# Re-ordering low parts, rotations and residuals, and moving the rotary swap copies to the sync engine's queue

## The chip, the cores and the metric

One core of a Trainium2 chip runs the program. The core has a matmul engine (TensorE, PE; its weight loads are listed as PEld), a vector engine (VectorE, DVE), an engine for activation functions (ScalarE, ACT), a general engine (GpSimd, POOL) and a sync engine (SyncE, SP), which here only issues transfers. Each engine runs its own instructions in order; engines wait for each other by semaphores. Transfers (DMAs) are issued from the queue of SP or POOL and are carried by 16 DMA engines. The metric is the device time of one execution, in microseconds: the lower the better.

## The reference

One step of a two-layer decoder, float32, for 256 prompt tokens and 8 sample tokens, which are handled side by side as 264 columns. A layer computes, on the same input h:

```python
z = x @ p['w_in']                       # q, kv6, gates, gla q/k/v, merge gates
k_win   = rope(kv6[:, :, 4], pos)       # rotary embedding of two of the six K/V rows
kv_rows = jnp.stack([kv6[:, :, 0], kv6[:, :, 1], rope(kv6[:, :, 2], pos), kv6[:, :, 3]], axis=2)
q_rot   = rope(q, pos)                  # and of the queries
...                                     # sparse attention and gated linear attention
h = layer_norm(alpha * h + merged @ w_out)
h = layer_norm(alpha * h + relu(h @ w1) ** 2 @ w2)

def rope(x, pos):
    x1, x2 = x[..., :half], x[..., half:]
    return concatenate([x1 * cos - x2 * sin, x2 * cos + x1 * sin], axis=-1)
```

The rotation pairs each feature with the one half a head (32 features) away.

## The kernel before

Activations lie feature by feature: a chunk is 128 features (partitions) by 264 tokens. A weight tile is 1024 x 256, 1 MB; it gives two output chunks. Each matmul is made in three passes on operands that are split in a high and a low part: high by high, high by low, low by high (lines 735 to 737, and 751 to 753 where the two chunks of a tile are done as a pair). For each tile ACT makes the high part (`split_hi`, line 1230) and DVE subtracts it to get the low part (`split_lo`, line 1656), each in two halves of four rows; PE waits for both halves of the low part. For the tiles of the gates and merge gates this is done chunk by chunk (`split_gate_hi`, line 1319; `split_gate_lo`, line 1728).

SP loads the 61 tiles of a layer into a ring of four buffers (`load`, line 477). The load of a tile waits until PE has used the tile four places earlier, so tiles go out one by one in the order of the code. Behind the four tiles `T_GLA` stand the rows of the key cache (`cached`, lines 494 to 497).

The order of the work is written out by hand for each engine. A layer begins with the queries (tiles `T_Q`, two tiles, four chunks), then K/V (`T_KV`, three tiles, six chunks kv0 to kv5), the first gate chunk, a small projection (line 712), the transposes of K/V rows (`rows_tr`), and three more gate chunks. In layer 1 the query tiles and the first K/V tile run while the second norm of layer 0 is made: the queries use the values before the norm, which DVE (`raw_z`) and ACT (`q_out`) correct afterwards.

The rotation (`rotated`, line 1740) is three DVE instructions on a chunk; the first reads a copy of the chunk in which the halves of each head are swapped. POOL issues these copies for four query chunks and for the chunks kv2 and kv4, four copies for each chunk, 24 in a layer (lines 605 to 614), each batch when its chunk has been taken out of the accumulator. In layer 0 DVE rotates two query chunks before the low part of the second K/V tile. In layer 1 it rotates four query chunks before the low part of the first gate chunk. All K/V transposes wait for all six rotations; each copy out of a transpose (`token_rows`, line 1755) comes after the last rotation on DVE.

A norm (`norm`, lines 1557 and 2148) makes sums over the chunks on PE, the mean and its square on ACT, the variance on DVE, the inverse root on ACT, and then scales the eight chunks one after the other. Between the variance and the scaling DVE makes the whole low part of the tile `T_M1 + 1` (behind the first norm) or `T_Q + 1` of the next layer (behind the second). ACT makes the high part of that tile before it reads the mean. After the second norm of layer 0 ACT adds the bias to all eight chunks of the residual (`shifted`, line 1595), and then goes on to the high part of the second K/V tile.

Ahead of each norm `residual` adds a chunk to the stream; ACT then squares it (`square`) and makes its high part (`raw_hi`), and DVE the low part of the same chunk (`raw_lo`).

Of the kernel before, what the change touches and what calls it, by code (L numbers as in the profile page):

```python
# [16 lines left out]
ACT = mybir.ActivationFunctionType  # L17
# [82 lines left out]
LINKS = (227, 34)  # L100


def build(nc, A, O):
# [35 lines left out]
    t_plan = (["q2", "q3", "vec"] + [f"kvt{i}" for i in range(6)]  # L139
# [8 lines left out]
    with ExitStack() as ctx:  # L148
# [215 lines left out]
        q_rot = Steps(sem("q_rot"), 6)  # L364
        q_mul = Steps(sem("q_mul"), 6)
        swap_in = [Steps(sem(f"swap_in{i}"), 64) for i in range(6)]
# [90 lines left out]
        def _(sp):  # L457
# [5 lines left out]
            for l in range(LAYERS):  # L463
# [99 lines left out]
        def _(pool):  # L563
# [16 lines left out]
            for l in range(LAYERS):  # L580
# [24 lines left out]

                for i in range(6):
                    src = qT[:, i, :] if i < 4 else kvT[:, 2 * (i - 3), :]
                    if i < 4:
                        pool.wait_ge(q_in.sem, q_in.at(l, i + 1))
                    else:  # L610
                        pool.wait_ge(acc.done, acc.emptied(l, f"kv{2 * (i - 3)}"))
# [63 lines left out]
        def _(pe):  # L675
# [20 lines left out]
            for l in range(LAYERS):  # L696
# [132 lines left out]
                for i in range(3):  # L829
                    rows_tr(2 * i)  # L830
                    rows_tr(2 * i + 1)
                    if i < 2:
                        gate_chunk(1 + i)
# [381 lines left out]
        def _(act):  # L1215
# [60 lines left out]
            for l in range(LAYERS):  # L1276
# [55 lines left out]

                if l == 0:
# [257 lines left out]
                def shifted(i, vb, c):  # L1591

                    lo = h_lo_d if i == 0 else x_lo_d
                    act.wait_ge(lo.sem, lo.at(l + i, c + 1))
                    A_(hT[:, c, :], hT[:, c, :], ACT.Identity, bias=lv[:, vb + c:vb + c + 1]).then_inc(h_ready.sem, 1)


                for i in range(8):
                    if i % 2 == 1 and i < 7:
                        split_hi(l, T_OUT + i // 2 + 2)  # L1600
                    square(0, i)
                    raw_hi(0, i)
                split_hi(l, T_M1 + 1)
# [8 lines left out]
                for i in range(4, 32):  # L1612
# [9 lines left out]
                    if 6 <= i < 6 + KD:  # L1622
                        shifted(0, V_L1B, i - 6)
                act.wait_ge(hid_lo_d.sem, hid_lo_d.at(l, 28))
                for t in range(16):
                    if t % 4 == 3:
                        for i in range(t // 2 - 1, t // 2 + 1):
                            square(1, i)
                            if l + 1 < LAYERS:
                                raw_hi(1, i)  # L1630
                    if t < 14:
                        split_hi(l, T_M2 + t + 2)
                    elif l + 1 < LAYERS:
                        split_hi(l + 1, t - 14)
# [9 lines left out]
        def _(dve):  # L1644
# [65 lines left out]
            for l in range(LAYERS):  # L1710
# [29 lines left out]
                def rotated(i, n):  # L1740
# [552 lines left out]
```

## Time and profile before

| | |
|---|---|
| median of 3 runs | 1019.47 us (1019.08 to 1019.83) |
| the profiled execution | 1022.85 us, of it the span of its instructions 1020.8 us |
| PE busy | 932.5 us, 91% of the span |
| PEld busy | 865.1 us, 85% |
| DVE busy | 684.9 us, 67% |
| ACT busy | 498.4 us, 49% |
| POOL busy | 164.1 us, 16% |
| mean granted clock of TensorE | 0.976 of full speed |

Times in the profile are microseconds from the start of the span. In a timeline, a row has its start, its length, engine, line and operation, what is written and read, and the count of instructions merged into it; in brackets stands how long the engine was idle before it, and what ended that. The arrow in a list of waits points from the one that waited to the one that let it go on. Granted clock 1.00 is the level of 2.4 GHz, 0.50 that of 1.2 GHz; a value between is a mean over both. The tile names are the program's: `BIG` holds queries, K/V and their swapped copies, `wlo` and `whi` are low and high parts, `acc`, `o`, `tr` and `sc` are accumulators.

### The profile page before, as it was taken

The page shows a single profiled execution, that of the slowest core. Times are in us where ns is not written, and L with a number is a line of the kernel's source. Part 1 is how long each engine was busy: PE and PEld are TensorE (multiplying, and loading weights), DVE is VectorE, ACT ScalarE, POOL GpSimd, SP SyncE. Part 2 cuts the span into 40 slices and gives each one's busy share as a digit, 9 for nine tenths or more (in the row PEclk, how much of TensorE's full clock was granted, in tenths as well). Part 3 has the DMA queues.
Part 4 walks back from the last instruction along what each step waited for, and adds up shares of the span by engine and source line. Part 5 has one row for each costly group of instructions (what it writes and reads, how often), then busy time and mean ns, then how long its engine had stood idle before and what let it go on. Part 6 is the DMA issues. An engine that isn't in the chain of part 4 may idle for free.

```text
span 1020.8 us, 18754 instructions
## 1 busy us (share of the span) xinstructions
PE 932.5 (91%) x7523; PEld 865.1 (85%) x7523; DVE 684.9 (67%) x1304; ACT 498.4 (49%) x993; POOL 164.1 (16%) x250
## 2 busy tenths in 40 slices
PE   4899798988899999999987989999889989999996
PEld 4887687877798999999986877878769989999995
DVE  5557667777678887555575766876868788764444
ACT  5332335455555776443462232555546468654342
POOL 5320820000113000001234153200010500000110
PEclk9999998999999999999998999999999999999998
DMA  9797761233345556555788594322334545655531
GB/s 237 204 247 182 187 206 42 85 83 77 95 165 165 164 168 190 182 174 198 166 217 207 154 238 152 100 83 83 83 89 148 161 146 169 193 176 180 192 125 43
DMA packets 161016, 157.11 MB, mean 154 GB/s; under 512 B 22050, under 2 KB 155522, under 8 KB 160866
## 3 DMA queue, kind: packets, MB, share of 16 engines
q1 hardware_dynamic: 156194, 143.46, 48.5%
q0 software_dynamic: 4736, 12.46, 4.4%
q8 instruction: 60, 0.98, 0.4%
q14 instruction: 26, 0.21, 0.1%
HBM read 149.21 MB, written 9.24 MB: 155 GB/s over the span
## 4 chain that ended last, share of the span: by engine, by line
PE 65%; DVE 22%; ACT 5%; issue 3%; DMA 3%; SPq 1%; POOL 0%; DVEq 0%; ACTq 0%
PE acc L735 16%; PE acc L736 15%; PE acc L737 15%; DVE wlo L1656 5%; PE sc L882 3%; PE acc L712 2%; PE tr L681 2%; DVE wlo L1728 2%; DVE st L1913 1%; DMA PS<-in_cache_win_kv 1%; ACT whi L1230 1%; PE sc L927 1%; DMA BIG<-BIG 1%; DVE big_parts L2184 1%; DVE BIG L1815 1%
## 5 line engine op out<-in xcount | busy, mean ns | idle before, releaser
L1656 DVE TENSOR_TENSOR wlo<-wt,whi 128x1024 fp32r<-128x1024 f32 x176 | 212.9, 1247 | 85.0 <-ACT whi L1230 83.3
L1230 ACT ACTIVATE whi<-wt 128x1024 fp32r<-128x1024 f32 x176 | 176.7, 1047 | 83.6 <-PE acc L737 73.1
L735 PE MATMUL acc<-big_parts,whi 128*128 128x264 f32 x704 | 201.0, 285 | 1.7 <-DVE hT L2146 0.8
L736 PE MATMUL acc<-big_parts,whi 128*128 128x264 f32 x704 | 199.6, 284 | 0.0
L737 PE MATMUL acc<-big_parts,wlo 128*128 128x264 f32 x704 | 199.4, 283 | 0.0
L737 PE MATMUL acc<-x_parts,wlo 128*128 128x264 f32 x528 | 155.2, 294 | 0.0
L735 PEld LDWEIGHTS acc<-big_parts,whi 128*128 128x128 f32 x704 | 132.6, 188 | 3.7 <-issue 2.2
L736 PEld LDWEIGHTS acc<-big_parts,whi 128*128 128x128 f32 x704 | 132.6, 188 | 0.1
L737 PEld LDWEIGHTS acc<-big_parts,wlo 128*128 128x128 f32 x704 | 132.0, 188 | 0.0
L735 PE MATMUL acc<-x_parts,h_parts 128*128 128x264 f32 x352 | 108.9, 309 | 10.9 <-DVE wlo L1728 10.9
L735 PE MATMUL acc<-h_parts,whi 128*128 128x264 f32 x416 | 118.2, 284 | 0.4 <-ACT onT L1287 0.4
L736 PE MATMUL acc<-h_parts,whi 128*128 128x264 f32 x416 | 117.9, 283 | 0.0
L737 PE MATMUL acc<-h_parts,wlo 128*128 128x264 f32 x416 | 117.8, 283 | 0.0
L737 PEld LDWEIGHTS acc<-x_parts,wlo 128*128 128x128 f32 x528 | 105.0, 199 | 0.0
L736 PE MATMUL acc<-x_parts,h_parts 128*128 128x264 f32 x352 | 104.2, 296 | 0.0
L735 PEld LDWEIGHTS acc<-x_parts,h_parts 128*128 128x128 f32 x352 | 71.0, 202 | 13.4 <-DVE wlo L1728 12.1
L735 PEld LDWEIGHTS acc<-h_parts,whi 128*128 128x128 f32 x416 | 78.3, 188 | 0.8 <-issue 0.8
L736 PEld LDWEIGHTS acc<-h_parts,whi 128*128 128x128 f32 x416 | 78.4, 188 | 0.0
L737 PEld LDWEIGHTS acc<-h_parts,wlo 128*128 128x128 f32 x416 | 78.0, 187 | 0.0
L1728 DVE TENSOR_TENSOR wlo<-wt,h_parts 128x1024 fp32r<-128x1024 f32 x40 | 50.0, 1253 | 33.4 <-ACT h_parts L1319 33.3
L736 PEld LDWEIGHTS acc<-x_parts,h_parts 128*128 128x128 f32 x352 | 71.0, 202 | 0.1
L1287 ACT ACTIVATE BIG<-acc 128x264 f32<-128x264 f32 x60 | 23.3, 389 | 97.4 <-PE acc L737 87.7
(396 smaller groups left out, 1863.8 us busy)
## 6 DMA issues: line engine op xcount, KB each, us to landing
wt<-in_mlp_w SPq DMA_DIRECT2D x64, 1024.0 KB, 5.3
wt<-in_w_in SPq DMA_DIRECT2D x34, 1024.0 KB, 6.6
wt<-in_w_out SPq DMA_DIRECT2D x8, 1024.0 KB, 5.4
BIG<-in_cache_nsa_kv SPq DMA_DIRECT2D x24, 256.0 KB, 5.1
wt<-in_w_in SPq DMA_DIRECT2D x16, 256.0 KB, 4.8
wt<-in_w_nsa_up SPq DMA_DIRECT2D x16, 256.0 KB, 4.0
wt<-in_w_gla_up SPq DMA_DIRECT2D x8, 512.0 KB, 5.1
out_win_kv_sample<-in_cache_win_kv POOLq DMA_DIRECT2D x2, 2040.0 KB, 13.3
```

The lines of the kernel that those rows point to most:

```text
L681: return nc.tensor.transpose(out, in_, cst[p0:p0 + np_, C_ID + p0:C_ID + p0 + np_])
L712: ins = mm(bank[0:m, 0:NT], w(k, n), mv(k), start=(first and k == 0), stop=(last and k == kn - 1))
L735: mm(bank[:, 0:NT], w[0](k0 + k, n), hi(k0 + k), start=(first and k == 0), stop=False)
L736: mm(bank[:, 0:NT], w[0](k0 + k, n), lo(k0 + k), start=False, stop=False)
L737: ins = mm(bank[:, 0:NT], w[1](k0 + k, n), hi(k0 + k), start=False, stop=(last and k == kn - 1))
L882: mm(b[:, 0:270], wk, rows, start=(lp == 0), stop=(lp == 15))
L927: ins = mm(bs[g][:, 256 * br:256 * br + 128 * (t + 1)], qR[64 * g:64 * g + 64, c, 128 * t:128 * t + 128], kvT[64 * g:64 * g + 64, 2 + 2 * ...
L1230: A_(whi[hi_buf(t)][:, 4 * a:4 * a + 4, :], wt[slot_of(l, t)][:, 1024 * a:1024 * a + 1024].rearrange("p (k n) -> p k n", k=4), ACT.Copy).t ...
L1287: A_(dst, acc.bank(name)[0:m, 0:NT], func, **kw).then_inc(acc.done, 1)
L1656: V.tensor_tensor(wlo[slot_of(l, t)][:, 4 * a:4 * a + 4, :], wt[slot_of(l, t)][:, 1024 * a:1024 * a + 1024].rearrange("p (k n) -> p k n", ...
L1728: V.tensor_tensor(wlo[slot_of(l, t)][:, :, cols], wt[slot_of(l, t)][:, :].rearrange("p (k n) -> p k n", k=KD)[:, :, cols], gate_hi(e), ALU ...
L1815: ins = V.tensor_copy(cmpT[64 * r:64 * r + 64, :, g, s, :].rearrange("p j (e c) -> p j e c", e=8), b[64 * g:64 * g + 64, :].rearrange("p ( ...
```

## The change

- SP issues the swap copies, in four batches of four copies, 16 in a layer: query chunks 0 and 1 together, 2 and 3 together, kv2, kv4. They stand between the loads of the four tiles `T_GLA`.
- In layer 0 DVE makes the low part of the second K/V tile before the first rotations. In layer 1 it makes the low part of the first gate chunk before all rotations, and rotates kv2 third.
- The K/V transposes wait only for the rotation that they need, and the even ones (four rows with kv2) go ahead of the odd ones (with kv4).
- In the norms the tile of before is made in two halves: one before the engine waits for the sums, one at the old place. This holds on ACT and on DVE.
- The bias of the residual (`shifted`) in layer 1 is added two chunks at a time between the evacuations of K/V chunks.
- `raw_hi` comes before `square`; `raw_lo` of a chunk comes after the next chunk's `residual`.

```diff
+ROWS_AT = (0, 2, 4, 1, 3, 5)
@@ sync engine
+                def swap(n):
+                    if n < 2:
+                        sp.wait_ge(q_in.sem, q_in.at(l, 2 * n + 2))
+                        dst, src = qS[:, 2 * n:2 * n + 2, :], qT[:, 2 * n:2 * n + 2, :]
+                    else:
+                        sp.wait_ge(acc.done, acc.emptied(l, f"kv{2 * n - 2}"))
+                        dst, src = qS[:, n + 2, :], kvT[:, 2 * n - 2, :]
+                    for h in range(2):
+                        a, b = 64 * h, 64 * h + 32
+                        sp.dma_start(dst[a:a + 32], src[b:b + 32]).then_inc(swap_in[n].sem, 16)
+                        sp.dma_start(dst[b:b + 32], src[a:a + 32]).then_inc(swap_in[n].sem, 16)
                 for i in range(4):
                     cols(T_GLA + i, w_in, OFF_GQ + i * 256)
+                    for n in (((0, 1), (), (2,), (3,)), ((), (0,), (2, 1), (3,)))[l][i]:
+                        swap(n)
@@ GpSimd
-                for i in range(6):
-                    src = qT[:, i, :] if i < 4 else kvT[:, 2 * (i - 3), :]
...
-                    for h in range(2):
-                        pool.dma_start(qS[64 * h:64 * h + 32, i, :], src[64 * h + 32:64 * h + 64, :]).then_inc(swap_in[i].sem, 16)
-                        pool.dma_start(qS[64 * h + 32:64 * h + 64, i, :], src[64 * h:64 * h + 32, :]).then_inc(swap_in[i].sem, 16)
@@ TensorE
+                    wait(q_rot.sem, q_rot.at(l, rotated_at[l].index(4 + i % 2) + 1))
                     if i == 0:
-                        wait(q_rot.sem, q_rot.at(l, 6))
...
+                for n, i in enumerate(ROWS_AT):
+                    rows_tr(i)
+                    if n in (1, 3):
+                        gate_chunk(1 + n // 2)
@@ ScalarE, K/V stage and norm
+                    if l > 0 and i in (0, 2, 4):
+                        for c in ((0, 1), (2, 3), (4, 5, 6, 7))[i // 2]:
+                            shifted(x_lo_d, l, V_L2B, c)
...
+                    ahead = (l, T_M1 + 1) if i == 0 else (l + 1, T_Q + 1) if l + 1 < LAYERS else None
+                    if ahead:
+                        split_hi(*ahead, (0,))
                     act.wait_ge(sc.ready, sc.filled(l, f"ln{i + 1}m"))
...
+                    if ahead:
+                        split_hi(*ahead, (1,))
...
-                        for c in range(KD):
-                            shifted(1, vb, c)
@@ VectorE
                 if l == 0:
                     split_lo(l, T_Q + 2)
+                    split_lo(l, T_Q + 3)
                     dve.wait_ge(tables_in, 16)
+                    rotated(0); rotated(1)
+                    split_lo(l, T_Q + 4)
+                    rotated(2); rotated(3)
+                    split_gate_lo(0); rotated(4); split_gate_lo(1); vectors(); rotated(5)
+                else:
+                    split_lo(l, T_Q + 3); raw_z(l, 1, 0); raw_z(l, 1, 1)
+                    split_lo(l, T_Q + 4); raw_z(l, 1, 2); raw_z(l, 1, 3)
+                    split_gate_lo(0)
+                    rotated(0); rotated(1); rotated(4)
+                    split_gate_lo(1)
+                    rotated(2); rotated(3); vectors(); rotated(5)
...
+                    if ahead:
+                        split_lo(*ahead, (0,))
                     dve.wait_ge(sc.ready, sc.filled(l, f"ln{i + 1}v"))
...
-                    if i == 0:
-                        split_lo(l, T_M1 + 1)
-                    elif l + 1 < LAYERS:
-                        split_lo(l + 1, T_Q + 1)
+                    if ahead:
+                        split_lo(*ahead, (1,))
```

Several calls that stand on lines of their own are put on one line here.

## Rows read from the trace of the kernel before

**Rows 1.** PE's waits: who waited for whom: us in total, times, longest.

```profile
PE acc L735 <- DVE wlo L1728: 10.9, 5, 6.3
...
PE acc L735 <- DVE wlo L1656: 6.4, 6, 3.4
```

**Rows 2.** Timeline of PE: the first matmul behind each wait.

```profile
42.94 0.39 PE L735 MATMUL acc<-x_parts,whi 128*128 128x264 f32 x1 [3.41 <-DVE wlo L1656]
...
327.23 0.39 PE L751 MATMUL tr<-big_parts,whi 128*128 128x266 f32 x1 [1.02 <-DVE wlo L1656]
...
334.72 0.39 PE L751 MATMUL acc<-h_parts,whi 128*128 128x264 f32 x1 [1.33 <-DVE wlo L1656]
...
524.87 0.39 PE L751 MATMUL acc<-x_parts,whi 128*128 128x264 f32 x1 [1.31 <-DVE wlo L1656]
...
533.33 0.39 PE L735 MATMUL acc<-x_parts,whi 128*128 128x264 f32 x1 [2.38 <-DVE wlo L1656]
...
551.58 0.59 PE L735 MATMUL acc<-x_parts,h_parts 128*128 128x264 f32 x1 [6.31 <-DVE wlo L1728]
...
573.52 0.39 PE L735 MATMUL acc<-x_parts,h_parts 128*128 128x264 f32 x1 [1.47 <-DVE wlo L1728]
```

**Rows 3.** Windows: length, busy us of PE, PEld, DVE, ACT, POOL; clock, DMA, GB/s.

```profile
44.00:48.00 4.00, 4.00 (x23) 4.00 (x23) 3.66 (x8) 0.31 (x1) 0.00 (x0) 0.60 0.01 4
...
532.00:536.00 4.00, 2.67 (x22) 2.67 (x23) 2.99 (x7) 1.92 (x5) 1.00 (x2) 1.00 0.86 262
...
551.00:556.00 5.00, 4.42 (x21) 4.42 (x21) 4.30 (x9) 0.00 (x0) 0.00 (x0) 0.52 1.08 235
```

**Rows 4.** Timeline of DVE in layer 0's K/V stage.

```profile
37.03 0.43 DVE L1744 TENSOR_TENSOR BIG<-BIG,cst 128x264 f32<-128x264 f32 x1 [5.62 <-DMA BIG<-BIG]
...
40.53 4.63 DVE L1656 TENSOR_TENSOR wlo<-wt,whi 128x1024 fp32r<-128x1024 f32 x4
```

**Rows 5.** Timeline of ACT in layer 0's K/V stage.

```profile
34.33 2.01 ACT L1230 ACTIVATE whi<-wt 128x1024 fp32r<-128x1024 f32 x2 [0.18 <-ACT BIG L1326]
...
47.69 0.39 ACT L1287 ACTIVATE BIG<-acc 128x264 f32<-128x264 f32 x1 [5.85 <-PE acc L737]
...
50.59 0.39 ACT L1287 ACTIVATE BIG<-acc 128x264 f32<-128x264 f32 x1 [2.51 <-PE acc L737]
```

**Rows 6.** Timeline of DVE in layer 1's K/V stage.

```profile
547.50 0.43 DVE L1744 TENSOR_TENSOR BIG<-BIG,cst 128x264 f32<-128x264 f32 x1 [4.76 <-DMA BIG<-BIG]
...
550.30 1.23 DVE L1728 TENSOR_TENSOR wlo<-wt,h_parts 128x1024 fp32r<-128x1024 f32 x1
```

**Rows 7.** Timeline of SP's queue, behind layer 0's K/V tiles.

```profile
33.76 0.37 SPq L477 DMA_DIRECT2D wt<-in_w_in  x1
...
59.74 0.62 SPq L496 DMA_DIRECT2D PS<-in_cache_win_kv  x1
...
68.10 1.95 SPq L497 DMA_DIRECT2D Vs<-in_cache_win_kv  x1
```

**Rows 8.** DMA issues of 27:30, 50:52 and 56:57: count, KB, us to landing.

```profile
wt<-in_w_in SPq DMA_DIRECT2D x1, 1024.0 KB, 8.3
...
wt<-in_w_in SPq DMA_DIRECT2D x1, 1024.0 KB, 5.3
...
BIG<-BIG POOLq DMA_DIRECT2D x1, 33.0 KB, 1.7
```

**Rows 9.** Chain that ended last: start us, us, what; the small projection.

```profile
59.37 3.70 PE acc L712 x16
```

**Rows 10.** Timeline of DVE in layer 0's first norm.

```profile
322.98 0.43 DVE L2152 SCALAR_TENSOR_TENSOR onT<-sc,onT 128x264 f32<-128x264 f32 x1 [1.75 <-ACT onT L1559]
...
324.83 2.35 DVE L1656 TENSOR_TENSOR wlo<-wt,whi 128x1024 fp32r<-128x1024 f32 x2
```

**Rows 11.** Timeline of ACT at the start of layer 1.

```profile
526.59 3.35 ACT L1595 ACTIVATE hT<-hT,lv 128x264 f32<-128x264 f32 x8
...
545.53 1.05 ACT L1319 ACTIVATE h_parts<-wt 128x1024 fp32r<-128x1024 f32 x1
```

More of the change, by code:

```diff
@@ L138, in build @@
                 + [f"m1_{i}" for i in range(4, 32)] + [f"m2_{i}" for i in range(8)])
-    t_plan = (["q2", "q3", "vec"] + [f"kvt{i}" for i in range(6)]
+    t_plan = (["q2", "q3", "vec"] + [f"kvt{i}" for i in ROWS_AT]
               + sum([[f"pairs{s}", f"keys{s}"] for s in range(NS)], []) + [f"glt{i}" for i in range(6)] + ["gate", "kcmp"] + [f"vcmp{i}" for i in range(3)]
@@ L364, in build @@
         q_rot = Steps(sem("q_rot"), 6)
+        rotated_at = [(0, 1, 2, 3, 4, 5), (0, 1, 4, 2, 3, 5)]
         q_mul = Steps(sem("q_mul"), 6)
-        swap_in = [Steps(sem(f"swap_in{i}"), 64) for i in range(6)]
+        swap_in = [Steps(sem(f"swap_in{i}"), 64) for i in range(4)]
         gla_silu = Steps(sem("gla_silu"), 1)
@@ L1331, in q_out, with shifted @@
                         raw_out(1, i, qT[:, i, :], ACT.Identity).then_inc(q_in.sem, 1)
+                def shifted(lo, ln, vb, c):
+                    act.wait_ge(lo.sem, lo.at(ln, c + 1))
+                    A_(hT[:, c, :], hT[:, c, :], ACT.Identity, bias=lv[:, vb + c:vb + c + 1]).then_inc(h_ready.sem, 1)
                 if l == 0:
@@ L1587, in norm @@
                         raw_cols(l + 1, 1, 3)
-                        for c in range(KD):
-                            shifted(1, vb, c)
[L1591 to L1595, printed above, removed]
                 for i in range(8):
@@ L1622, in _ @@
                     if 6 <= i < 6 + KD:
[L1623 removed]
+                        shifted(h_lo_d, l, V_L1B, i - 6)
                 act.wait_ge(hid_lo_d.sem, hid_lo_d.at(l, 28))
@@ L1627, in _ @@
                         for i in range(t // 2 - 1, t // 2 + 1):
-                            square(1, i)
                             if l + 1 < LAYERS:
                                 raw_hi(1, i)
+                            square(1, i)
                     if t < 14:
                         split_hi(l, T_M2 + t + 2)
-                    elif l + 1 < LAYERS:
-                        split_hi(l + 1, t - 14)
+                    elif t == 14 and l + 1 < LAYERS:
+                        split_hi(l + 1, T_Q)
                 norm(1, V_L2B)
@@ L1739, in _, with rotated @@
                 cos, sin = cst[:, C_COS:C_COS + NT], cst[:, C_SIN:C_SIN + NT]
-                def rotated(i, n):
+                def rotated(i):
                     src, dst = (qT[:, i, :], qR[:, i, :]) if i < 4 else (kvT[:, 2 * (i - 3), :],) * 2
-                    dve.wait_ge(swap_in[i].sem, swap_in[i].at(l, 64))
+                    n = rotated_at[l].index(i) + 1
+                    batch = swap_in[i // 2 if i < 4 else i - 2]
+                    dve.wait_ge(batch.sem, batch.at(l, 64))
                     link(V.tensor_tensor(tmpA[:, :], qS[:, i, :], sin, ALU.mult))
@@ L1755, in token_rows, with vectors @@
                     V.tensor_copy(dst[0:m, g, 512 * a:512 * a + n], b[0:m, 0:n]).then_inc(tb.done, 1)
+                def vectors():
+                    b = tr_in("vec")
+                    dve.wait_ge(h_ready.sem, h_ready.at(l, 8))
+                    V.tensor_copy(lv[:, :], b[:, 0:V_N]).then_inc(tb.done, 1)
                 if l == 0:
                     split_lo(l, T_Q + 2)
+                    split_lo(l, T_Q + 3)
                     dve.wait_ge(tables_in, 16)
-                    rotated(0, 1)
@@ L1761, in _ @@
-                    rotated(1, 2)
-                split_lo(l, T_Q + 3)
-                if l > 0:
+                    rotated(0)
+                    rotated(1)
+                    split_lo(l, T_Q + 4)
+                    rotated(2)
+                    rotated(3)
+                    split_gate_lo(0)
+                    rotated(4)
+                    split_gate_lo(1)
+                    vectors()
+                    rotated(5)
+                else:
+                    split_lo(l, T_Q + 3)
@@ L1778, in _ @@
-                dve.wait_ge(h_ready.sem, h_ready.at(l, 8))
-                V.tensor_copy(lv[:, :], b[:, 0:V_N]).then_inc(tb.done, 1)
-                rotated(5, 6)
+                    split_gate_lo(0)
+                    rotated(0)
+                    rotated(1)
+                    rotated(4)
+                    split_gate_lo(1)
+                    rotated(2)
+                    rotated(3)
+                    vectors()
+                    rotated(5)
                 dve.wait_ge(stored, l * (16 * STORES))
-                for i in range(6):
+                for n, i in enumerate(ROWS_AT):
@@ L2148, in norm @@
                 def norm(i, vg, vb, first):
+                    ahead = (l, T_M1 + 1) if i == 0 else (l + 1, T_Q + 1) if l + 1 < LAYERS else None
+                    if ahead:
+                        split_lo(*ahead, (0,))
                     dve.wait_ge(sc.ready, sc.filled(l, f"ln{i + 1}v"))
@@ L2222, in _ @@
                             residual(1, i)
-                            if l + 1 < LAYERS:
-                                raw_lo(1, i)
+                            if l + 1 < LAYERS and i >= 1:
+                                raw_lo(1, i - 1)
                     if t < 14:
```

34 lines of the change are left out of this document (9 added, 25 removed).

## The prediction, made before the changed kernel was run

> **What bounds the kernel now.** I read the page's busy shares first: TensorE (PE) is busy 91% of the span, so the end moves only where PE stands still or runs at its lower clock. The waits of PE come next. Two of them belong to the low parts of weights, which VectorE (DVE) makes: 10.9 us before the gate chunks (line 1728) and 6.4 us before whole tiles (line 1656) [rows 1]. The timeline of PE says where: 3.41 us at 42.94 (third K/V chunk, layer 0), 2.38 us at 533.33 (the same, layer 1), 6.31 us at 551.58 (first gate chunk, layer 1), 1.02 and 1.33 us at 327 and 335 (the two tiles behind the first norm), 1.31 us at 524.87 (the tile behind the second norm), 1.47 us at 573.52 [rows 2]. The clock by windows shows a second price. After the two longest stalls the granted clock is 0.60 and 0.52 of full speed for some 4 us, so much of those matmuls ran at 1.2 GHz; around the 2.38 us stall it stayed at 1.00 [rows 3].
>
> Why DVE is late is seen on its own timeline. In layer 0 it sits 5.62 us on a rotary swap copy at 37.03, does two rotations, and only at 40.53 turns to the low parts that PE has lacked since 39.53 [rows 2, 4]; ScalarE (ACT) had begun the high parts of that tile at 34.33 [rows 5]. In layer 1 it sits 4.76 us on a swap copy at 547.50, rotates twice more, and starts the low part of the first gate chunk at 550.30 [rows 6].
>
> **The change, part by part**, on the times of the profiled execution (span 1020.8 us, 1022.85 us in all).
>
> *Layer 0, rotation behind the next tile.* DVE now makes the low parts of the second K/V tile before it waits for a copy. ACT has them ready as high parts from 34.33 on at 2.01 us a tile [rows 5]; DVE needs about 2.3 us a tile (four halves in 4.63 us [rows 4]), so the tile is complete near 37.8, before PE asks at 39.5. The stall of 3.41 us goes. With it goes the slow clock behind it: the chunk begun at 42.94 is taken out at 47.69, 4.75 us later, the next one 2.90 us after that [rows 2, 5]; 1.85 us of it is clock. Late next is the third K/V tile. PE asks for it two chunks on, at 39.5 + 2 x 2.9 = 45.3, and now two rotations stand before it on DVE. A rotation is about 1.4 us (two rotations and a wait of 0.7 lie between 37.03 and 40.53 [rows 4]).
>
> These hang on the copies. They are now on the sync engine (SP), behind the weight tile issued at 33.76 [rows 7]. Four copies stand for two chunks (sixteen per layer in place of 24). The trace has no such copy on SP. Its issue lies between 0.37 us (a tile) and 1.95 us (the slowest of the cache rows); I take the ordinary small transfer's 0.62 us, nearest in size [rows 7]. So the first four are out at 34.1 + 4 x 0.62 = 36.6 and all eight at 39.1, before the next tile's turn at 39.5. Landing lies between 1.7 us after issue, the row of a copy with little beside it, and the landing of the tile ahead [rows 8]. I take the tile's, since the copies beside tiles kept DVE waiting 5.62 us [rows 4]: 33.76 + 5.3 = 39.1 from an ordinary tile, 42.1 from the slowest one of 8.3 us [rows 8]. From 39.3: two rotations to 42.1, low parts to 44.5, before 45.3. Cost nothing, with 0.8 us in hand; from 42.1 the tile is complete at 47.3 and PE stands 2.0 us. Gain 3.41 + 1.85 = 5.2 us, of which 2.0 are at risk.
>
> The Trainium skill speaks against this move: "DMA: Bandwidth & Descriptors", section "Queues, rings and completion order", says that an engine takes the descriptors of one ring in order and takes turns between rings. By it POOL's copies could slip between a tile's packets, and SP's cannot. By that rule the copies land with the tile and the gain is 5.2 to 3.2 us; by the row of a lone copy they land at 38.3 and it is 5.2 us.
>
> The K chunks' copies of layer 0 stand behind the last two tiles, which go out when PE has filled the fourth and the sixth chunk, at 45.3 and 51.1: with 5.3 us each they land at 50.6 and 56.4, and the rotations end near 52 and 58. The transposes that want them come after a gate chunk of 2.9 and the small projection of 3.70 us [rows 9], at 57.7, and the even ones, which need only the first rotation, now go first. Cost nothing; with that cover gone it is the delay itself.
>
> *Both first norms.* DVE has half a low-part tile less between variance and scaling. Before, the whole tile (2.35 us at 324.83) stood there [rows 10]. Now one half is done while DVE waits for the sums, in which it idled 1.75 us before 322.98 [rows 10], and the squared mean comes earlier, as ACT has half a tile less ahead of it. The path shortens by 1.2 us and perhaps 0.2 for the earlier mean: 1.4. Of PE's two waits the 1.02 us goes and the 1.33 us shrinks to about 1.0. Gain 1.4 us, and layer 1 repeats it: 2.8 us.
>
> *Second norm, layer 0 to 1.* The same halving moves the tile for which PE waited 1.31 us [rows 2] forward; I take 1.1 of the 1.2 us, as the last residual's square now comes after its high part. The eight shifting copies of the residual, 3.35 us in a row on ACT at 526.59 [rows 11], leave the place before the high parts of the second K/V tile. That tile is then complete before PE wants it, and the 2.38 us wait goes. In its place PE waits about 0.4 us for ACT to empty the first K/V chunk (0.39 us [rows 5]), as both chunks of the pair end together. Net 2.0 us.
>
> *Layer 1, first gate chunk.* Its low part now comes before all rotations. On PE the first pair of chunks ends at 533.33 - 2.38 - 1.1 = 529.85; with the 0.4 the third starts at 530.25, and four chunks of 2.9 later, at 541.85, the gate chunk is asked for. On ACT the gate's high part stands behind the fourth chunk, full at 536.05. Before that ACT has three evacuations (0.39), one tile (2.0), three query outputs and four shifts (0.42 each, the outputs taken alike), 6.1 us from 529.85; the third output waits for DVE's products behind the third tile's low parts, about 536.2. So the fourth chunk is out near 537.6, the high part (1.05 us [rows 11]) near 539.0, the low part (1.23 [rows 6]) at 540.3, with 1.5 us in hand. The 6.31 us goes. The slow clock goes with it: 5.0 us at a granted 0.52 [rows 3] do the work of about 2.9, one chunk [rows 5], so 2.1 us. Late next are the rotations: transposes start at 541.85 + 2.9 + 3.7 = 548.5, and the K chunk that the first of them need is third in the new order, two chunks' rotations (2.8) and its own (1.4) behind 540.3, near 544.5. Gain 8.4 us.
>
> *SP's queue.* In layer 1 SP waits for query chunks between tiles; behind it stand the next tile and the cache rows. The first wait ends with the second query output, near 534.5, before the next tile's own at 536.05. The last four copies delay the cache rows by 4 x 0.62 = 2.5 us; between the last chunk, 541.85, and the rows' first use lie four gate chunks and the small projection, some 15 us, as before. Cost nothing; without this cover 2.5 us a layer. *POOL* loses its copies; its stores wait for the same transposes as before. *Residuals*: the low part of one chunk is made after the next residual; no wait of PE hangs on it. *The wait at 573.52* follows from copies behind the last transposed rows, which are shorter now: 0.25 us per layer, 0.5.
>
> Sum: 5.2 + 2.8 + 1.1 + 2.0 + 8.4 + 0.5 = 20.0 us. 1022.85 becomes 1002.9; the median of the three runs is 3.4 below the profiled one, and the same difference on it gives 1019.47 - 20.0 = 999.5.
>
> **The rivals.**
> *A, copies late behind the tile.* For it: tiles landed after 8.3 us while other traffic ran, just before this place [rows 8]. Against: from 33.76 on a tile has fewer copies beside it than before. Ring order, the page's rule above, is what would do it. Price 2.0 us, and 1.8 more if the stall costs the clock: 1001.5 to 1003.3.
> *B, ACT takes DVE's place in layer 1.* Between the K/V chunks ACT now has six evacuations, eight shifts, four query outputs, two tiles and two gate chunks, nearly 14 us in a stage of 16. For it: it must empty the fourth chunk before the sixth starts at 538.95, and I have it out at 538. Against: nothing else waits there. If DVE's query products come 2.5 us later, PE waits 3 to 5 us in all: 1002.5 to 1004.5.
> *C, slower: SP's issue.* If every copy holds SP as long as the slowest cache row, 1.95 us [rows 7], eight of them run from 34.1 to 49.7. The first four land at 43.6, so the third K/V tile comes 3.6 us late, and the clock falls (1.8). The last copy is out at 49.7 + 8 x 1.95 + two tiles = 66.2, and the transposes of 57.7 come through 10 us late: 15.4 us against the forecast. In layer 1 the four pairs of waits and copies end near 566, 21 us later than in the forecast, of which 5 us of cover remain: 16. That is 999.5 + 31 = 1031. It decides from about 1.5 us a copy; one row in the trace is that long, the others are 0.6.
> *D, the waits only move.* If the next late thing (cache rows, or the copies behind 573) holds the same point of time, nothing is gained in the two K/V stages, only 4 us in the norms: 1015.5. Against: the cache rows wait for PE's own steps, so they move along.
>
> **How the numbers follow.** Forecast 0.55 (998 to 1001.5); A 0.14; B 0.17; more than forecast, if the waits near 573 and their layer-0 twin shrink further, 0.05 (996); C 0.04; D 0.03; no change 0.02. The range 996 to 1006 holds the forecast, A and B. About 0.2% (2 us) is what a measurement can tell from no change: faster 0.94, same 0.02, slower 0.04.
>
> **What would show it.** Right: no idle of PE before layer 0's third K/V chunk and layer 1's first gate chunk and a granted clock of 1.00 behind both; about 0.4 us of idle before layer 1's third chunk; one wait, not two, behind each first norm. Wrong: a stall before the fifth K/V chunk of layer 0 with a swap copy behind it (A), PE waiting for ACT's evacuations (B), SP issues above 1 us (C). The forecast fails altogether if the first transposed cache rows start at their old times.

## The result, and the profile after

The changed kernel takes 995.84 us (median of 4 runs, 995.61 to 998.91), the kernel before 1019.65 us beside it (4 runs, 1019.08 to 1024.13): a ratio of 0.976, 95% interval 0.973 to 0.980. The gain between medians is 23.8 us. 20.0 were forecast; the time is 3.7 us under the forecast and 0.16 us under the low end of the range. A second set of five runs gave 997.83 us against 1021.44, ratio 0.977 (0.975 to 0.979), so the gain holds, while executions of one kernel lie up to 7 us apart (1009.24 to 1016.6 in experiment 6). The profiled execution took 995.61 us.

First the page's busy shares after; PE was busy 932.5 us of 1020.8 before.

```profile
span 993.7 us, 18747 instructions
...
PE 925.0 (93%) x7523; PEld 860.8 (87%) x7523; DVE 676.1 (68%) x1304; ACT 498.7 (50%) x993; POOL 139.1 (14%) x202
```

PE's waits for low parts after, against 10.9 and 6.4 us [rows 1]: 11.7 us of the gain stand in these two rows.

```profile
PE acc L742 <- DVE wlo L1738: 4.2, 4, 1.3
...
PE acc L742 <- DVE wlo L1666: 1.4, 5, 0.7
```

Then where they are on PE's timeline, in the order of [rows 2]. Of its seven places three are empty now: layer 0's third K/V chunk, the place of 327.23, and the first gate chunk of layer 1 (here 530.30, with no bracket). The third K/V chunk of layer 1 waits 0.22 us for ACT in place of 2.38 for DVE. One wait is new, 0.72 us at 45.68 before the fifth K/V chunk of layer 0; the one at 71.54 is the twin of 550.91 in layer 0 and was 1.58 us.

```profile
45.68 0.39 PE L742 MATMUL acc<-x_parts,whi 128*128 128x264 f32 x1 [0.72 <-DVE wlo L1666]
...
71.54 0.39 PE L742 MATMUL acc<-x_parts,h_parts 128*128 128x264 f32 x1 [1.34 <-DVE wlo L1738]
...
323.38 0.39 PE L758 MATMUL acc<-h_parts,whi 128*128 128x264 f32 x1 [0.47 <-DVE wlo L1666]
...
512.31 0.39 PE L758 MATMUL acc<-x_parts,whi 128*128 128x264 f32 x1 [0.54 <-DVE wlo L1666]
...
518.60 0.36 PE L742 MATMUL acc<-x_parts,whi 128*128 128x264 f32 x1 [0.22 <-ACT BIG L1293]
...
530.30 0.37 PE L742 MATMUL acc<-x_parts,h_parts 128*128 128x264 f32 x1
...
550.91 0.39 PE L742 MATMUL acc<-x_parts,h_parts 128*128 128x264 f32 x1 [1.33 <-DVE wlo L1738]
```

The clock in windows at the places of [rows 3] (the seventh figure behind the length): 1.00 where 0.60 and 0.52 stood.

```profile
44.00:48.00 4.00, 3.28 (x27) 3.07 (x27) 3.83 (x8) 1.34 (x2) 0.00 (x0) 1.00 0.48 128
...
530.00:535.00 5.00, 5.00 (x37) 4.21 (x36) 3.40 (x7) 2.67 (x4) 0.00 (x0) 1.00 0.74 189
```

DVE in layer 0 [rows 4] has its low parts first, then waits 3.03 us for a copy, does two rotations in 2.82 us and makes the next tile's low parts, done 2.3 us later. That is 0.72 us after PE asked for them.

```profile
35.06 2.36 DVE L1666 TENSOR_TENSOR wlo<-wt,whi 128x1024 fp32r<-128x1024 f32 x2 [4.03 <-ACT whi L1236]
40.45 0.43 DVE L1756 TENSOR_TENSOR BIG<-BIG,cst 128x264 f32<-128x264 f32 x1 [3.03 <-DMA BIG<-BIG]
...
43.27 2.36 DVE L1666 TENSOR_TENSOR wlo<-wt,whi 128x1024 fp32r<-128x1024 f32 x2
```

SP's queue [rows 7]: the tile, then eight copies of 0.58 to 0.64 us each, the next tile behind them. (In layer 1 one of the sixteen issues took 1.37 us, at 526.14.)

```profile
33.40 0.37 SPq L479 DMA_DIRECT2D wt<-in_w_in  x1
33.81 0.64 SPq L527 DMA_DIRECT2D BIG<-BIG  x1
...
35.75 0.60 SPq L528 DMA_DIRECT2D BIG<-BIG  x1
...
38.29 0.59 SPq L528 DMA_DIRECT2D BIG<-BIG  x1
39.20 6.17 SPq L479 DMA_DIRECT2D wt<-in_w_in  x2
```

And DVE in layer 1 [rows 6]: the first gate chunk's low part is done 2.3 us before PE uses it at 530.30.

```profile
526.81 1.22 DVE L1738 TENSOR_TENSOR wlo<-wt,h_parts 128x1024 fp32r<-128x1024 f32 x1 [1.75 <-ACT h_parts L1325]
527.95 0.43 DVE L1756 TENSOR_TENSOR BIG<-BIG,cst 128x264 f32<-128x264 f32 x1
```

To see which stage gave what, I took the time between two matmuls that both kernels have (starts on PE's timeline, profiled executions):

| stage on PE | before | after | gain | forecast |
|---|---|---|---|---|
| layer 0: first query matmul to fifth gate chunk | 57.09 | 52.62 | 4.47 | 5.45 |
| layer 0: third output chunk to seventh hidden chunk (first norm) | 41.89 | 38.15 | 3.74 | 1.4 |
| from there to layer 1's third K/V chunk (second norm) | 192.32 | 188.85 | 3.47 | 3.1 |
| layer 1: third K/V chunk to fifth gate chunk | 40.19 | 32.31 | 7.88 | 8.65 |
| layer 1: first norm, as above | 41.89 | 38.09 | 3.80 | 1.4 |
| layers 0 and 1: fifth gate chunk to the end of the cache rows | 48.47, 48.17 | 45.88, 47.68 | 3.08 | 0 |

(The 0.5 us of the wait at 573.52 are shared between the two gate stages. The first norm's stage is the one that expectations below call the stage "from the last output transposes to the third hidden tile's first chunk".) The first five rows make 23.36 us, close to the 23.8 of the medians. The last row is most of what the profiled executions differ by (27.2 us) beyond that. In the second profiles of both kernels (experiments 8 and 9) its two stages take 49.22 and 46.46 us before, 46.37 and 46.39 us after; single values of one kernel lie up to 1.7 us apart, so it stays open whether part of the 3 us belongs to the change. So the surplus over the forecast is in the first norms: 7.54 us for 2.8.

Where it comes from is on DVE's timeline during the output projection. Before, it did residual, wait of 0.90 us for ACT's high part, low part, next residual; the last residual ran at 319.42, 20.30 us after PE began this stage at 299.12.

```profile
306.07 0.93 DVE L2184 SCALAR_TENSOR_TENSOR big_parts<-hT,lv,big_parts 128x264 fp32r<-128x264 f32 x1 [0.90 <-ACT big_parts L1296]
306.92 0.42 DVE L2146 SCALAR_TENSOR_TENSOR hT<-hT,acc 128x264 f32<-128x264 f32 x1
307.26 2.91 DVE L1656 TENSOR_TENSOR wlo<-wt,whi 128x1024 fp32r<-128x1024 f32 x2
...
319.42 0.42 DVE L2146 SCALAR_TENSOR_TENSOR hT<-hT,acc 128x264 f32<-128x264 f32 x1
```

After, DVE waits for PE and not for ACT, and the last residual runs 17.78 us after the stage's start at 291.60.

```profile
303.55 0.43 DVE L2170 SCALAR_TENSOR_TENSOR hT<-hT,acc 128x264 f32<-128x264 f32 x1 [1.25 <-PE acc L744]
...
304.64 2.58 DVE L1666 TENSOR_TENSOR wlo<-wt,whi 128x1024 fp32r<-128x1024 f32 x2 [0.26 <-ACT whi L1236]
...
309.38 0.43 DVE L2170 SCALAR_TENSOR_TENSOR hT<-hT,acc 128x264 f32<-128x264 f32 x1 [1.25 <-PE acc L744]
```

Read as a period: from one odd residual to the next, DVE took 6.26 us before (306.92 to 313.18) and 5.83 after (303.55 to 309.38); PE needs 5.8 for the two chunks. DVE was the slower of the two, and the norm, which can begin only with the last residual, got what these delays added up to: it came 2.52 us later behind the stage's start.

### The profile page after: what moved, and what is told of

Read it like the earlier page. It is cut to its first block, busy times and chain, and to the rows that moved or that the text cites. A ratio compares the mean times of both kernels' runs of the same rounds, so it can differ in the third digit from the quotient of the medians.

```text
span 993.7 us, 18747 instructions
## 1 busy us (share of the span) xinstructions
PE 925.0 (93%) x7523; PEld 860.8 (87%) x7523; DVE 676.1 (68%) x1304; ACT 498.7 (50%) x993; POOL 139.1 (14%) x202
## 4 chain that ended last, share of the span: by engine, by line
PE 70%; DVE 18%; ACT 4%; issue 3%; DMA 2%; SPq 2%; DVEq 0%; ACTq 0%
PE acc L742 17%; PE acc L743 17%; PE acc L744 16%; PE sc L888 3%; DVE wlo L1666 2%; PE acc L719 2%; PE tr L688 2%; DVE wlo L1738 2%; DVE st L1937 1%; PE sc L933 1%; PE acc L758 1%; DVE BIG L1839 1%; PE acc L760 1%; PE acc L759 1%; DMA BIG<-BIG 1%
## 5 line engine op out<-in xcount | busy, mean ns | idle before, releaser
L1666 DVE TENSOR_TENSOR wlo<-wt,whi 128x1024 fp32r<-128x1024 f32 x176 | 209.6, 1227 | 94.1 <-ACT whi L1236 92.7
L744 PEld LDWEIGHTS acc<-x_parts,wlo 128*128 128x128 f32 x528 | 103.0, 195 | 0.0
```

The lines of the kernel that those rows point to most:

```text
L744: ins = mm(bank[:, 0:NT], w[1](k0 + k, n), hi(k0 + k), start=False, stop=(last and k == kn - 1))
L1666: V.tensor_tensor(wlo[slot_of(l, t)][:, 4 * a:4 * a + 4, :], wt[slot_of(l, t)][:, 1024 * a:1024 * a + 1024].rearrange("p (k n) -> p k n", ...
```

## The experiments

Each edit is to the changed kernel, but for the third, which adds one part to the kernel before. Gains inside a norm are too small for the medians, so the stage times of the table decide there.

**1. The residual order undone** (five runs).

```diff
-                    raw_hi(0, i)
                     square(0, i)
+                    raw_hi(0, i)
...
-                    if i >= 1:
-                        raw_lo(0, i - 1)
...
-                raw_lo(0, KD - 1)
+                    raw_lo(0, i)
```

(The same for residual 1.)

> The changed kernel with the old order around the residual: squares before high parts on ACT, the low part of a chunk right behind its own residual on DVE. Theory 1 (the residual order was worth some 2.4 us at each first norm, which the prediction priced at nothing): 995.8 + 5 = about 1001 us, and PE again waits for the residual before the third and fifth output chunk (0.3 us each) and for POOL's sums at the norm. Theory 2 (all that the norms gained comes from making the low part in two halves): 996 us, no such waits.

Measured: 1000.55 us, ratio 0.979 (0.977 to 0.982); each first norm 40.61 us, 2.46 and 2.52 more than in the changed kernel. PE's timeline has three waits back in the list, of which the prediction had looked at the last alone:

```profile
303.66 0.36 PE L742 MATMUL acc<-big_parts,whi 128*128 128x264 f32 x1 [0.17 <-DVE hT L2170]
...
310.75 1.32 PE L776 MATMUL sc<-onT,cst 128*128 128x264 f32 x4 [0.28 <-POOL onT L674]
...
325.52 0.39 PE L758 MATMUL acc<-h_parts,whi 128*128 128x264 f32 x1 [1.31 <-DVE wlo L1666]
```

PE waits for the residual to empty a bank, for POOL's sums of the residuals, and longer for the low part behind the norm. Added up by starts of matmuls: up to the seventh output chunk 0.70 us more (the bank waits before the fifth and the seventh chunk; the one before the fifth is not in the list, but 0.40 us lie there from matmul to matmul, from 297.00, where 0.12 is usual); before the sums 0.45; the sums themselves 0.46 (2.05 in place of 1.59); the low part 0.84. That is 2.45 of the 2.46 us. The order was worth 5 us in both layers, and the first theory held; only the bank waits stand one pair of chunks later than it had them.

At the second norm the same order was worth nothing: the stage with it takes 188.84 us here and 188.85 in the changed kernel. In the kernel before DVE has the 0.90 us waits there too, but a pair of residuals comes only with every fourth tile, and between the pairs DVE idles for ACT (up to 3.44 us), so it has the time:

```profile
504.77 2.36 DVE L1656 TENSOR_TENSOR wlo<-wt,whi 128x1024 fp32r<-128x1024 f32 x2 [3.44 <-ACT whi L1230]
...
508.37 0.93 DVE L2184 SCALAR_TENSOR_TENSOR h_parts<-hT,lv,h_parts 128x264 fp32r<-128x264 f32 x1 [0.90 <-ACT h_parts L1296]
```

**2. The tile behind each norm whole again** (five runs).

```diff
-                        split_lo(*ahead, (0,))
...
-                        split_lo(*ahead, (1,))
+                        split_lo(*ahead)
```

(The same with `split_hi` on ACT.)

> The changed kernel with the tile in the norms made whole again (high part before the mean on ACT, low part between variance and scaling on DVE). Theory 1: 1.2 to 1.4 us at each of three norms, 995.8 + 4 = about 1000 us. Theory 2 (the halves made the whole gain of 3.8 us at each first norm): 995.8 + 8.5 = about 1004 us.

Measured: 1001.5 us, ratio 0.980 (0.978 to 0.983). First norms 39.36 and 39.40 us: 1.21 and 1.31 more; the stage with the second norm 190.16, 1.31 more. In layer 0 PE waits again for the low part of the tile behind the norm:

```profile
325.49 0.39 PE L758 MATMUL acc<-h_parts,whi 128*128 128x264 f32 x1 [1.30 <-DVE wlo L1664]
```

So the halves gave what I had forecast for them (1.4, 1.4 and 1.1), and the two terms add up to the 3.77 us of the table (mean of 3.74 and 3.80): 2.5 + 1.25.

**3. The kernel before with the residual order alone** (six runs). The diff is that of experiment 1, the other way round.

> The kernel before with one part of the change alone: ScalarE makes the high part of a residual ahead of its square, and VectorE makes the low part after the next residual. Theory 1 (the step priced at nothing is a gain of its own, 2.5 us at each first norm, as its removal from the changed kernel cost 2.46): the stage from the last output transposes to the third hidden tile's first chunk takes 39.4 us in place of 41.9 in both layers, and the time is some 5 us under the kernel before, a ratio near 0.995. Theory 2 (it pays only together with the split tile behind the norm): 41 to 42 us per stage, ratio 0.998 to 1.000.

Measured: 1015.84 us against 1021.44, ratio 0.994 (0.992 to 0.997). First norms 39.39 and 39.36 us in place of 41.89. So it is a gain of its own.

**4 and 5. Each engine's half of that order alone** (one run each): in one ACT makes the square first again, in the other DVE makes the low part directly behind its residual again.

> The changed kernel with ScalarE's half of the residual order undone: the square comes ahead of the high part again, VectorE still makes the low part after the next residual. Theory 1 (the gain of 2.46 us per first norm comes from VectorE no longer sitting on ScalarE's high part): the stage from the last output transposes to the third hidden tile's first chunk stays at 38.1 to 38.6 us. Theory 2 (it comes from ScalarE's order): it goes back to 40.6 us.

> The changed kernel with VectorE's half of the residual order undone: the low part directly behind its own residual, ScalarE still makes the high part ahead of the square. Theory 1 (VectorE's wait for the high part is what counts, and ScalarE's order only shortens it by one instruction): 39 to 40 us for the stage, between 38.1 and 40.6. Theory 2 (ScalarE's order is the cause): 38.1 to 38.3 us.

Measured: with DVE's half alone 38.09 and 38.08 us per first norm, as in the changed kernel (995.18 us in one run); with ACT's half alone 38.89 and 38.91 (998.64 us). DVE's timeline with ACT's half alone: it still waits for the high part, 0.58 us in place of 0.90.

```profile
311.12 0.54 DVE L2209 SCALAR_TENSOR_TENSOR big_parts<-hT,lv,big_parts 128x264 fp32r<-128x264 f32 x1 [0.58 <-ACT big_parts L1302]
```

DVE's half does all of it; ACT's half, which only shortens the wait, brings 1.7 of the 2.5 us by itself, so that the stage is 0.1 us under the range that the first theory gave. Taking the wait away needs only one of the two, the one on the engine that waits.

**6. DVE's old order of rotations and low parts, the copies on SP** (four runs).

```diff
-                    split_lo(l, T_Q + 3)
                     dve.wait_ge(tables_in, 16)
                     rotated(0)
                     rotated(1)
+                    split_lo(l, T_Q + 3)
...
-                    split_gate_lo(0)
                     rotated(0)
                     rotated(1)
-                    rotated(4)
-                    split_gate_lo(1)
                     rotated(2)
                     rotated(3)
+                    split_gate_lo(0)
+                    rotated(4)
+                    split_gate_lo(1)
```

> The changed kernel with DVE's old order of rotations: in layer 0 two rotations before the low parts of the second K/V tile, in layer 1 four before the low part of the first gate chunk; copies stay on SP's queue. Theory 1 (the place on DVE decides): PE stands about 5 us before the third K/V chunk of layer 0 and 5 to 6 us before layer 1's first gate chunk, each with a slow clock behind it: 995.8 + 14 = about 1010 us. Theory 2 (the new queue brings the copies in time): 999 us or less.

Measured: 1011.13 us, ratio 0.990 (0.986 to 0.994). The gate stages take 60.92 us (layer 0, 8.30 more than after) and 39.86 us (layer 1, 7.55 more). PE's waits:

```profile
46.47 0.59 PE L742 MATMUL acc<-x_parts,whi 128*128 128x264 f32 x1 [6.79 <-DVE wlo L1666]
...
546.61 0.59 PE L742 MATMUL acc<-x_parts,h_parts 128*128 128x264 f32 x1 [6.64 <-DVE wlo L1738]
```

The order on DVE carries both K/V gains. In layer 0 this kernel is 3.83 us behind the kernel before: DVE got the first copy at 41.24, against 37.03 from POOL's queue [rows 4]. SP, behind a tile, issues the copies later (and here four copies serve two chunks, where POOL's first four served one); the new order hides all but 0.72 us of it.

**7. The copies back on POOL's queue, four for two chunks as in the change** (five runs): `pool.dma_start` in place of `sp.dma_start`, after POOL's loads.

> The changed kernel with its sixteen swap copies a layer issued by POOL's queue in the same batches; all orders on the other engines are the new ones. Theory 1 (the queue is worth nothing, the order on DVE did it): 995.1 to 996.3 us; the 0.7 us wait before the fifth K/V chunk of layer 0 goes or stays. Theory 2 (the move to SP's queue is a gain of its own): 998 us or more, with PE waiting for a rotation or for cache rows.

Measured: 997.68 us, between the two forecasts; ratio 0.975 (0.972 to 0.978), beside the changed kernel's 0.976 and 0.977 no difference. The first stage is 51.83 us, 0.79 shorter (0.43 between the second profiles), and no wait stands before the fifth K/V chunk. POOL issued the last copy of the first batch at 32.51, SP at 35.75. DVE starts its first rotation without waiting for a copy, 2.84 us earlier than with SP's queue:

```profile
32.51 0.50 POOL L619 DMA_DIRECT2D BIG<-BIG  x1
...
37.61 0.43 DVE L1757 TENSOR_TENSOR BIG<-BIG,cst 128x264 f32<-128x264 f32 x1
```

But PE lost 3.7 us to landed cache rows, where the changed kernel had lost 0.9. That made a second theory: the queue decides when the rows land.

**8 to 10. Second profiles** of the changed kernel (five runs), of the kernel before and of experiment 7 (one run each), with no edit.

> The changed kernel once more, for a second profile and for comparison with the others of this call. If the DMA waits before the cache-row work of a layer (0.9 us in its first profile, 3.7 us with the swap copies on POOL's queue, 4.2 us in the kernel before) follow from the queue that the copies are on, this profile shows under 1.5 us of them again; if they only vary from run to run, it may show anything from 0 to 4 us. Its other waits should come out as in the first profile within 0.2 us, and the time within 995 to 999 us.

> The kernel before once more, for a second profile. Waits of PE for landed cache rows were 4.2, 3.3 and 3.7 us in the three profiles with the swap copies on POOL's queue and 0.0 to 2.5 us in the seven with them on SP's. Theory 1 (they belong to the queue): over 3 us again. Theory 2 (they vary from run to run): anything from 0 to 4 us, and a value under 2.5 ends theory 1. Its other waits as in the first profile.

> The changed kernel with the swap copies back on POOL's queue, a second profile. Theory 1 (cache-row waits belong to the queue): over 3 us of them again. Theory 2 (they vary): a value under 2.5 us. In either case no wait before the fifth K/V chunk of layer 0, as the copies beside the tile land early.

Measured: 997.83 us, 1021.25 us and 994.5 us. PE's waits for cache rows (`PS<-in_cache_win_kv`) in the second profile of the kernel before:

```profile
PE tr L681 <- DMA PS<-in_cache_win_kv: 1.9, 1, 1.9
```

and in that of experiment 7:

```profile
PE tr L689 <- DMA PS<-in_cache_win_kv: 1.0, 1, 1.0
```

Over 3 us were expected of both if the queue decided. Over all profiles they lie at 4.2, 3.3, 3.7, 1.9 and 1.0 us with POOL's queue and between 0.0 and 2.5 us with SP's: they vary by up to 2.7 us within one kernel, and no effect of the queue is shown. None is ruled out either: the means are 2.8 and 1.1 us. The second profile of the changed kernel has 0.7 us of them, and 0.29 us in place of 0.72 before the fifth K/V chunk, where the copy came 0.4 us earlier (40.02); that is more than the 0.2 us within which its other waits had been expected again. In the second profile of experiment 7 DVE does wait for the first copy:

```profile
38.19 0.43 DVE L1757 TENSOR_TENSOR BIG<-BIG,cst 128x264 f32<-128x264 f32 x1 [0.90 <-DMA BIG<-BIG]
```

**11. The shifting copies back at the end of the second norm** (four runs). In the changed kernel they stand behind the first, third and fifth K/V chunk, two, two and four of them.

```diff
-                    if l > 0 and i in (0, 2, 4):
-                        for c in ((0, 1), (2, 3), (4, 5, 6, 7))[i // 2]:
-                            shifted(x_lo_d, l, V_L2B, c)
...
+                        for c in range(KD):
+                            shifted(x_lo_d, l + 1, vb, c)
```

> The changed kernel with the eight shifting copies of the second norm back at its end on ScalarE, where the kernel before had them. Theory 1 (they were what made layer 1's second K/V tile late): PE waits about 2 us before the third K/V chunk of layer 1, where it waits 0.2 now, and the time is 2 us over the changed kernel's in this call. Theory 2 (the split tile behind the norm already took that wait): under 0.5 us of wait there, and the time is the same within 1 us.

Measured: 999.21 us, ratio 0.979 (0.976 to 0.981). The stage up to layer 1's third K/V chunk takes 191.02 us, 2.17 more, and PE has the old wait:

```profile
519.42 0.39 PE L742 MATMUL acc<-x_parts,whi 128*128 128x264 f32 x1 [2.39 <-DVE wlo L1665]
```

2.0 had been forecast for it; with the 1.31 of experiment 2 that makes the 3.47 of the table.

**12. An attempt to go further** (five runs): the last two kinds of low-part waits, by order on DVE.

```diff
+                    split_lo(l, T_Q + 4)
                     rotated(0)
                     rotated(1)
-                    split_lo(l, T_Q + 4)
...
+                split_gate_lo(4)
...
-                split_gate_lo(4)
```

(The second edit moves the gate chunk's low part ahead of the eight copies that stood before it.)

> Two moves on VectorE: in layer 0 the low parts of the third K/V tile come ahead of all rotations; in both layers the low part of the fifth gate chunk comes ahead of the copies that are there now in front of it. Theory 1 (both remaining waits for low parts are a matter of order on VectorE): the 0.72 us before the fifth K/V chunk and the 1.34 and 1.33 us at the fifth gate chunks go, 3.4 us in all, and the time is 3 us under that of the changed kernel in this call. Theory 2 (what was put behind is late next): rotations or cache rows come late by what was gained, PE waits for transposes instead, and the time is the same within 1 us.

Measured: 996.96 us, ratio 0.976 (0.974 to 0.978): no difference from the changed kernel. PE's waits at the gate chunks are gone, and the same time stands one step later, at the cache rows' scores (0.68 us there in the changed kernel):

```profile
74.67 1.05 PE L861 MATMUL sc<-PT,Qz 128*64 128x257 f32 x4 [2.27 <-DVE PT L1850]
...
554.83 1.95 PE L861 MATMUL sc<-PT,Qz 128*64 128x257 f32 x4 [2.28 <-DVE PT L1850]
```

DVE was busy there for 3.49 of the 4 us from 72 to 76: what is put ahead pushes the copies for PE back. In layer 1 the one longer wait is followed by a window at the lower clock, 554 to 558 at 0.57, and the second group of score matmuls behind it starts 11.78 us later in place of 10.29; in layer 0, behind the like wait, the clock stayed at 1.00. No version tried beats the changed kernel by more than a measurement can tell.

## Why the prediction was wrong, and where it was right

**The step that failed** is the one sentence on the residuals: "the low part of one chunk is made after the next residual; no wait of PE hangs on it." It was priced at nothing and is worth 2.46 and 2.52 us, 5 us in the kernel (experiments 1 and 3). The sum with it is 25, and with the other terms as measured 23.4: the first norms gave 4.74 us more than forecast and the second 0.37, the two gate stages 1.75 less, so the total is nearer than its terms. I had read PE's list of waits for its two long rows and asked of this step only whether one of them named it. What hung on it was split over five places: two waits of PE for a bank that the residual empties (0.70 us), one for POOL's sums (0.45), slower sums (0.46), and a longer share of the wait behind the norm (0.84), which stood in [rows 2] under the name of the low part. The view that would have shown it is DVE's timeline of that stage: four waits of 0.90 us behind ACT in a loop whose period (6.26 us) was longer than PE's (5.8), ahead of a norm that waits for its last pass.

**Norm terms.** 1.4 per first norm for the halves: 1.21 and 1.31. "One wait, not two" is what the trace shows; I had left 1.0 us of the second, and it is 0.47. The halves alone did not shorten it (1.31 with the old residual order, experiment 1), and neither did the residuals' order alone (1.30 with the whole tile, experiment 2); the kernel before had 1.33. It takes both. 1.1 for the second norm: 1.31. 2.0 for the third K/V chunk of layer 1: 2.17, with 0.22 us of waiting for ACT in place of the 0.4 taken.

**Layer 0's K/V stage.** 5.2 us forecast (5.45 with its share of the wait at the fifth gate chunk, which went from 1.58 to 1.34 us); 4.47 measured. The stall and the slow clock went. The price of the clock, 1.85 us, is less firm than it looked: in the two profiles of the kernel before the granted clock of 44 to 48 is 0.60 and 0.74 and the stage takes 57.09 and 56.99 us, but in experiment 3's, with the same order here and a stall of 3.11 us, it is 1.00 and the stage takes 55.26:

```profile
44.00:48.00 4.00, 4.00 (x35) 4.00 (x34) 3.21 (x7) 0.39 (x1) 1.62 (x4) 1.00 0.07 17
```

Rival A came true in part: the first four copies were all issued by 36.35, near the 36.6 worked out, but DVE had them at 40.45 and not at 39.1, so the low parts were 0.72 us late, 0.29 in the second profile. The price of 2.0 us for it was an upper end, and the clock did not fall. The landing of the tile ahead, taken as the latest, was too early: that tile landed 5.8 us after its issue at 33.40, near 39.2, and the copies after it.

What made SP's copies later than POOL's was their issue. From the end of the batch's last issue to DVE's first rotation it took 4.10 us on SP's queue (3.71 in the second profile, 4.38 in experiment 6), and on POOL's at most 4.60 and 5.59 us in the two profiles of experiment 7, 4.42 in the kernel before. So the way did not take longer behind a tile; SP came to the copies 3.2 to 3.6 us later. The rule of the Trainium skill that was set against this move ("DMA: Bandwidth & Descriptors", section "Queues, rings and completion order": one ring in order) would have shown as a longer way on SP's queue; no run here shows that.

**Layer 1's gate stage.** 8.65 forecast, 7.88 measured. The 6.31 us wait and the clock went as described: the first gate chunk takes 3.08 us to the next step in place of 5.00, 1.92 for the clock where 2.1 were taken, and its low part came with 2.3 us in hand where 1.5 were worked out. Rival B (ACT takes DVE's place) shows as 0.22 us and no more. What was overlooked is a new wait a step later, where the sum had the rotations in time: PE's transposes wait for DVE's copy of the vectors (`lv`), which comes behind five rotations, one of them after 1.46 us of waiting for the copy of kv2. From the small projection to the next gate chunk it takes 4.90 us in place of 4.33; the second profile has 0.42 us of this wait, and both of experiment 7 have 0.72.

```profile
537.89 0.63 PE L688 MATMUL tr<-cst,BIG 128*128 128x128 f32 x4 [0.15 <-DVE lv L1773]
```

Beyond that the stage itself varies: its wait was 6.31, 5.04 and 4.58 us in three profiles with the old order, the stage 40.19, 41.17 and 39.53 us.

**SP, POOL and the wait at 573.52.** Issues of 0.58 to 0.64 us per copy (0.62 taken), with a single one of 1.37, end rival C. The wait at the fifth gate chunk shrank by 0.24 and 0.14 us (0.25 each taken). Rival D fails: the first transposes of cache rows move along, from 74.43 to 69.81 and from 571.67 to 549.20.

**The range.** The measured time is 0.16 us under its low end, less than executions of one kernel differ by; that the forecast fell short is shown by the stage times, not by this edge. The case "more than forecast" was held open for shorter waits near 573 alone, with 0.05. An edit priced at nothing because no wait names it should have had an upper end too: from the trace, 0.90 us for each of the four waits per norm, 3.6 us per layer, which would have put the low end at 999.5 - 7.2 = 992.3.

## What to carry to other kernels

An edit is not free because no wait of the bottleneck bears its name. Where an engine feeds a reduction in a loop, compare its period with the bottleneck's; if it is longer, the waits inside it are paid in part in the loop and in part behind it, under other names. Where that engine has idle time between its passes, as at the second norm here, the same waits cost nothing. A wait inside such a loop can be removed on the waiting engine alone, by doing the dependent step one pass later.

## What the runs showed of the hardware

- DVE and POOL were slower where they ran side by side: the low-part tile took 2.36 us alone and 2.91 us beside POOL's adds, which took 1.67 and 1.74 us there and 0.75 with DVE idle just before. That one slows the other was not tried by itself. POOL's timeline of the kernel before, beside the DVE row at 307.26:

```profile
305.24 0.75 POOL L667 TENSOR_TENSOR onT<-onT,hT 128x264 f32<-128x264 f32 x1 [1.91 <-DVE hT L2146]
...
307.42 1.67 POOL L667 TENSOR_TENSOR onT<-onT,hT 128x264 f32<-128x264 f32 x1 [0.71 <-DVE hT L2146]
309.05 1.74 POOL L667 TENSOR_TENSOR onT<-onT,grT 128x264 f32<-128x264 f32 x1
```

- Waits of PE for cache rows were 4.2 and 1.9 us in two executions of the kernel before, 3.7 and 1.0 us in two of experiment 7: that alone is as large as most terms of the sum.
- A swap copy was in use 3.7 to 5.6 us after the end of its batch's last issue, on SP's queue behind a tile (3.71 to 4.38) as on POOL's (4.42 to 5.59).
- Like waits of PE were not always followed by the same clock: 3.41 and 3.11 us at one place by 0.60 and 1.00 in the next window of 4 us (the kernel before and experiment 3), 2.27 and 2.28 us in the two layers by 1.00 and 0.57 (experiment 12).
